# Stick-breaking attention: the order of ScalarE's and VectorE's operations inside a step

## The diff under test

In a step of ScalarE, taking step t+2's scores out of the bank and splitting off step t+1's high part move ahead of the wait for step t's subtraction and of its last exponential. In a step of VectorE, the softplus of step t+1 moves ahead of the subtraction of step t. TensorE's program, the buffers and the semaphores stay as they are.

```diff
@@ scalar engine @@
                 def step(t):
+                    if t + 2 < NSTEP:
+                        evacuate(t + 2)
                     if t + 1 < NSTEP:
                         log_part(t + 1)
+                    if t + 1 < NSTEP:
+                        high(t + 1)
                     n = steps[t][4]
                     act.wait_ge(s["tsub"], t + 1)
                     act.activation(a[:, t % 3, 0:n], a[:, t % 3, 0:n], ACT.Exp).then_inc(s["ax"], 1)
-                    if t + 1 < NSTEP:
-                        high(t + 1)
-                    if t + 2 < NSTEP:
-                        evacuate(t + 2)
@@ vector engine @@
                     if u < NU:
                         turn(u, x)
-                    exponent(t)
                     if t + 1 < NSTEP:
                         softplus(t + 1)
+                    exponent(t)
                     if u < NU:
                         turn(u, x + 1)
```

## The program it belongs to

```python
def sb_block(q_blk, qpos_blk, k, v, kpos, bias):
    z = jnp.einsum('bqhd,bkhd->bhqk', q_blk, k) * (HEAD_DIM ** -0.5)
    z = z + bias[None, :, None, None]
    mask = kpos[None, :] < qpos_blk[:, None]
    log_beta = jax.nn.log_sigmoid(z)
    log_rem = jnp.where(mask, log_beta - z, 0.0)          # -softplus(z)
    later = lax.cumsum(log_rem, axis=3, reverse=True) - log_rem
    a = jnp.where(mask, jnp.exp(log_beta + later), 0.0)
    return jnp.einsum('bhqk,bkhd->bqhd', a, v)
```

## The kernel as it stood

| | |
|---|---|
| time, median of 3 runs | 2708.78 us (2707.54 to 2709.01) |
| profiled execution: its own time, its span | 2707.54 us, 2705.8 us |
| busy in the span: TensorE, VectorE, ScalarE | 2431.7, 986.9, 855.7 us |
| first and last subtraction L1863 (start) | 1816.7 and 2466.5 us |
| one subtraction L1863, median of 144 | 0.596 us |
| one page turned L1895, mean of 172 | 0.967 us |

### One profiled run, no edit

How to read it: one execution, slowest core, us unless ns; L and a number is a source line. 1 busy time by engine, 2 the same in 40 slices (tenths; PEclk the granted TensorE clock), 3 DMA queues, 4 the chain that set the end, 5 groups by cost and what they waited for, 6 DMA issues and landing times. The chain is left out here.

```text
span 2705.8 us, 42572 instructions
## 1 busy us (share of the span) xinstructions
PE 2431.7 (90%) x17253; PEld 2019.8 (75%) x17253; DVE 986.9 (36%) x1469; ACT 855.7 (32%) x1662; POOL 191.1 (7%) x377
## 2 busy tenths in 40 slices
PE   4699999996599879999999989669999999996999
PEld 4599999895478769999999989556555555552787
DVE  5422343103321140121102210348777777753311
ACT  4321111113210041111110011336776666775200
POOL 0000000101000000000001110120111111110000
PEclk7799999988699969999999999879999999997999
DMA  5422200302343242234223120827999999974432
GB/s 171 141 74 81 81 28 23 111 22 80 140 138 105 69 143 95 87 108 135 99 95 109 43 101 1 257 93 246 371 390 387 387 384 386 395 275 136 147 93 72
DMA packets 203708, 426.34 MB, mean 158 GB/s; under 512 B 22965, under 2 KB 116257, under 8 KB 203497
## 3 DMA queue, kind: packets, MB, share of 16 engines
q1 hardware_dynamic: 193209, 387.58, 40.8%
q0 software_dynamic: 10304, 36.05, 3.6%
HBM read 361.75 MB, written 62.37 MB: 157 GB/s over the span
## 5 line engine op out<-in xcount | busy, mean ns | idle before, releaser
L80 PE MATMUL o_bank<-o_w_hi,o_y_hi 128*128 128x512 f32 x576 | 229.7, 399 | 58.8 <-DVE o_w_lo L1247 57.6
L81 PE MATMUL o_bank<-o_w_lo,o_y_hi 128*128 128x512 f32 x576 | 227.9, 396 | 0.0
L82 PE MATMUL o_bank<-o_w_hi,o_y_lo 128*128 128x512 f32 x576 | 227.6, 395 | 0.0
L80 PEld LDWEIGHTS o_bank<-o_w_hi,o_y_hi 128*128 128x128 f32 x576 | 110.3, 191 | 87.7 <-issue 47.0
L1895 DVE STREAM_TRANSPOSE b_kt<-bf_kraw 128x768 f32<-128x768 f32 x172 | 166.2, 967 | 0.0
L1371 ACT ACTIVATE i_stage<-i_bank 128x352 f32<-128x352 f32 x108 | 50.1, 465 | 347.7 <-PE i_bank L82 347.7
L2058 PEld LDWEIGHTS b_krow<-b_kt,b_qd 128*32 128x32 f32 x3072 | 104.5, 111 | 69.4 <-issue 65.7
L80 PE MATMUL i_bank<-h_hT_hi,h_w_hi 128*128 128x352 f32 x432 | 140.7, 326 | 2.1 <-PEq L75 2.1
L80 PE MATMUL i_bank<-h_hT_hi,i_w_hi 128*128 128x352 f32 x432 | 141.0, 326 | 0.0
L2005 PE MATMUL b_zbank<-bf_qh,bf_kh 128*128 128x512 f32 (+3 forms) x288 | 133.1, 545 | 8.5 <-PEq L75 8.5
L82 PE MATMUL i_bank<-h_hT_hi,i_w_lo 128*128 128x352 f32 x432 | 140.1, 324 | 0.0
(11 more groups left out here) (308 smaller groups left out, 5607.9 us busy)
## 6 DMA issues: line engine op xcount, KB each, us to landing
bf_vpage<-in_cache_sb_v_dram SPq DMA_DIRECT2D x128, 768.0 KB, 7.4
bf_kraw<-in_cache_sb_k_dram SPq DMA_DIRECT2D x172, 384.0 KB
l_w<-in_cache_sb_k_dram SPq DMA_DIRECT2D x84, 384.0 KB
o_y<-scratch_yT SPq DMA_DIRECT2D x18, 1024.0 KB, 6.6
o_w<-in_w_out_dram SPq DMA_DIRECT2D x16, 1024.0 KB
l_w<-in_w_in_sb_dram SPq DMA_DIRECT2D x8, 1536.0 KB
i_w<-in_w_in_sb_dram SPq DMA_DIRECT2D x8, 1536.0 KB
l_w<-in_cache_mem_k_dram SPq DMA_DIRECT2D x16, 512.0 KB, 4.3
```

The lines of the kernel that those rows point to most:

```text
L80: pe.matmul(out, stat_hi, mov_hi, start=first, stop=False)
L81: pe.matmul(out, stat_hi, mov_lo, start=False, stop=False)
L82: return pe.matmul(out, stat_lo, mov_hi, start=False, stop=last)
```

## Measured

New time over old: 1.0131, so slower.

| | before | changed |
|---|---|---|
| time, median | 2708.78 us | 2742.93 us (2740.48 to 2749.77) |
| ratio, 95% interval | | 1.0131 [1.0112, 1.0149] |
| span of the profiled execution | 2705.8 us | 2746.1 us |
| key units without value pages, first L2058 to first L2100 | 71.2 us | 82.2 us |
| key units and value pages, first L2100 to last L2058 | 521.1 us | 541.7 us |

The kernel became 34.2 us slower. Of the attention stage's 35.6 us more in the profiled execution, 11.0 lie in its start, 20.6 in the long stretch, 4.0 in the tail. The profiled executions took 2707.54 and 2747.85 us, so their spans differ by 40.3 us, more than the medians do.

What follows compares the result with a forecast made beforehand. TensorE was taken to bound the long stretch, busy 515.3 of 525 us. Long stretch +3, tail +3 and start +2 sum to +8 us, less rounding: 2708.8 + 7 = 2716 us, between 2700 and 2738.

Steps and rivals of the forecast that it cites:

- the price in the long stretch, +3 us: Key units with value pages: little room in TensorE's steps, so lumps of sample work break through; +3 us after at most 4 won back.
- still comes behind the same three operations: Long stretch, VectorE: the low part, 11.3 us of TensorE's waits, keeps its place behind three operations, so little gain there.
- The chain that the prediction added up: One step of 512 columns: scores 1.12, four ScalarE passes 4 x 0.65, softplus 0.69, high part 0.63, last Exp 0.63 = 5.7 us.
- The half microsecond of room: Long stretch: TensorE's steps of about 4.6 us were said to leave the chain only about half a microsecond.
- The start, +2 us forecast: Stretch without value pages: loses as much per step as the tail's long steps, over its 14 steps, +2 us.
- The tail, +3 us forecast: Tail, ScalarE busy 48.9 of 65 us: about ten long steps lose 0.3 to 0.4 us each, +3 us.
- An order of ScalarE and VectorE can win back at most the 9.7 us that TensorE idles there: Long stretch: TensorE, busy 515.3 of 525 us, sets the pace, so reordering gains at most its idle 9.7 us.

## Review

### Why the prediction was right on the side and wrong on the size

The prediction said 2716 us, between 2700 and 2738, slower being likeliest; the kernel took 2742.93 us, 34 us more than before and above the range. Its terms, +3, +3 and +2, add up to 8, of which it used 7, and the upper end of 2738 rests on none of them.

**The main cause, of which the prediction had the first half.** The change puts ScalarE's evacuation of step t+2 ahead of the logarithm of step t+1. TensorE makes the scores of t+2 only at the head of step t, so the logarithm, whose own input has been ready for a step, waits with it. Behind it follow softplus, subtraction, page turn and low part on VectorE, with the high part on ScalarE beside them, before TensorE can add the low part. With the evacuation moved to the end of ScalarE's step and all else as changed, the kernel took 2712.8 us, ratio 1.0022 to before instead of 1.0131: with the rest of the change in place, about 30 of the 34 us hang on that place of the evacuation. The second half is what stands beside it. With the evacuation moved to the head of the kernel before and nothing else changed, the time was 2718.6 us, 10 us more; with ScalarE's whole new order and VectorE's old one it was 2728.7 us; VectorE's swap, which puts the subtraction behind the late softplus, adds the last 14 us. With the logarithm put first and the evacuation second it took 2690.7 us, 52 us under the changed kernel.

**The step that failed: the price in the long stretch, +3 us.** The stretch in which key units and value pages run together took 541.7 us instead of 521.1, so that term is 20.6 us. The prediction held that on VectorE the low part "still comes behind the same three operations" and expected little there. They are the same three, softplus, subtraction and page turn, but now all three stand behind the late logarithm, the subtraction too, which ran ahead of the softplus before. With VectorE's order put back and ScalarE's left as changed, the stretch took 527.6 us: 14.1 of the 20.6 us hang on that swap (one profiled execution each). The chain that the prediction added up for a step of 512 columns, 5.7 us of scores, four ScalarE passes, softplus, high part and last Exp, misses it as well. The last Exp is not on TensorE's way to its running sums, and what is on it was left out: VectorE's subtraction of 0.68 us, its page turn of 0.97 us and the low part of 0.65 us. In the trace of one such step it is 6.51 us from the scores to the matmul of the low part, where TensorE was ready for it after 6.02 us, and TensorE's step there took 5.28 us instead of 4.52. The half microsecond of room does not follow from the prediction's numbers either: 5.7 us is longer than the step of 4.6 us that it was set against. In 500 us TensorE's waits for the low part rose from 11.3 to 35.2 us on its weight loads and from 4.7 to 20.1 us on its matmuls.

**The start, +2 us forecast, 11.0 measured.** From the first key unit to the first value page it took 82.2 us instead of 71.2. There are no value pages there to fill TensorE's steps, and a lump of work on the new tokens makes the late logarithm worse. The timeline of the changed kernel, in a step of 384 columns:

```profile
1844.91 1.30 DVE L1926 TENSOR_TENSOR b_dz<-b_dz,c_neg_new 32x32 f32<-32x32 f32 x12
...
1846.25 0.52 ACT L1826 ACTIVATE b_dz<-b_dz 32x384 f32<-32x384 f32 x1 [2.57 <-DVE b_dz L1926]
...
1846.68 0.66 ACT L1754 ACTIVATE b_soft<-b_zbank,c_rowb 128x512 f32<-128x512 f32 x1
...
1848.97 0.56 DVE L1845 SCALAR_TENSOR_TENSOR b_spl<-b_z,b_soft 128x384 f32<-128x384 f32 x1 [1.86 <-issue]
1849.44 0.42 DVE L1863 TENSOR_TENSOR b_a<-b_z,b_cbank 128x256 f32<-128x256 f32 x1
...
1849.91 0.39 PE L2032 MATMUL b_cbank<-b_spl_hi,b_before_r 128*128 128x256 f32 x1 [2.77 <-DVE b_a L1863]
```

VectorE's twelve additions hold up ScalarE, the evacuation still goes ahead of the logarithm, VectorE waits for it with the softplus, and TensorE idles 2.77 us for a subtraction that stands behind. At the same place the kernel before lost 0.32 us to the subtraction and 1.03 us to the high part. The evacuation's place matters here by itself: with it at the head and nothing else changed the start took 77.9 us, and with it last and all else as changed 73.4 us.

The clock adds to it. The whole start, in the kernel before and then in the changed one (us, PE, PEld, DVE, ACT, POOL busy, PEclk, DMA share, GB/s):

```profile
1813.90:1885.10 71.20, 64.53 (x793) 43.73 (x795) 60.06 (x127) 46.87 (x106) 11.37 (x25) 0.93 0.74 248
```

```profile
1819.60:1901.80 82.20, 70.81 (x790) 49.29 (x792) 60.17 (x127) 48.11 (x108) 11.01 (x25) 0.83 0.67 223
```

For the same instructions TensorE was busy 6.3 us longer and idle 4.7 us longer. One group of 24 matmuls out of it (start us, length us), again before and then changed:

```profile
1844.31 2.86 PE L2129 MATMUL b_vout<-b_dz,bf_vpage 32*128 32x32 f32 x24
```

```profile
1854.99 5.33 PE L2129 MATMUL b_vout<-b_dz,bf_vpage 32*128 32x32 f32 x24
```

Two slices of the changed kernel, then of the kernel before, which do not hold the same work, since the changed kernel is about 7.5 us later here:

```profile
1840.00:1850.00 10.00, 7.23 (x98) 4.17 (x97) 6.95 (x23) 5.43 (x13) 0.00 (x0) 1.00 0.52 160
1850.00:1860.00 10.00, 9.35 (x86) 8.22 (x86) 4.69 (x7) 3.89 (x9) 0.00 (x0) 0.53 0.49 159
```

```profile
1840.00:1850.00 10.00, 8.64 (x93) 6.81 (x94) 7.19 (x11) 6.83 (x14) 0.00 (x0) 0.91 0.51 160
1850.00:1860.00 10.00, 10.00 (x122) 6.04 (x120) 9.02 (x14) 7.63 (x14) 0.00 (x0) 0.92 0.58 184
```

After ten microseconds with 7.23 us of TensorE busy and that gap at their end, the granted clock of the next ten is 0.53, nearly all of them at the lower of its two levels, 1.2 GHz; before, with 8.64 us busy, it stays at 0.92. Clock and waits were not measured apart. By the busy times, up to about 6 of the 11.0 us go with the lower clock, which is an estimate, since TensorE's busy time can hold waiting too. The Trainium skill, page "TensorE: Matmul & The Clock Gate", section "What's actually happening", says that the gate goes by how busy TensorE has lately been; these rows agree, though not every pair of slices does: in the kernel before, 7.81 us busy from 1820 to 1830 us is followed by ten microseconds at 1.00.

**The tail, +3 us forecast, 4.0 measured.** Near: 64.3 us instead of 60.3. With VectorE's order put back it is 64.2 us, so here ScalarE's order makes the loss, as forecast.

**"An order of ScalarE and VectorE can win back at most the 9.7 us that TensorE idles there", in the long stretch, "and the 3.5 us of the 65 us tail": wrong.** With ScalarE in the order logarithm, evacuation, high part, Exp and VectorE swapped, the time from the first value page to the last key unit was 509.6 us instead of 521.1, the tail 55.0 us instead of 60.3, and the kernel took 18 us less than before. TensorE's busy time, whose ends the profile models, was taken as a bound. But for the same instructions of this stretch, at a granted clock of 1.00, it was 511.7 us before, 517.4 in the changed kernel and 506.0 in the faster one, so part of it was waiting; the weight loads stayed at 295.5, 294.3 and 295.7 us. In a fixed 500 us they therefore follow the pace: 282.9 us before, 270.4 in the changed kernel, 290.0 in the faster one, which is -4.4% and +2.5% against stretches that are 4.0% longer and 2.2% shorter. The Trainium skill, page "Perfetto Trace Analysis", section "Identifying the Most-Contended Engine", warns that matmul busy time does not tell how near TensorE is to its limit and names the busy share of weight loads as one of two measures to use instead. These runs agree: with matmuls busy 98.1% and weight loads 56.6% of 500 us, the same work could still be done in 2.2% less time.

**The swap on VectorE, which the prediction passed over.** It forecast little of it either way. With ScalarE in the changed order, the swap undone gave 2728.7 us, so it is worth 14 us of loss there: VectorE runs its program in order and stands still for a late logarithm with a subtraction, a page turn and the low part behind it. With the logarithm first, ahead of the evacuation, the same swap gains about 7 us (2698.0 to 2690.7 us, in intervals that just meet). Alone in the kernel before it costs 50 us (2758.8 us), by another way: Exp, high part, evacuation, logarithm, softplus and subtraction then form a closed loop of ScalarE and VectorE, 5.05 us for 512 columns. The Trainium skill, page "PSUM — Partial Sum Buffer", section "Engine vs sequencer instructions", calls the queues of ScalarE and VectorE strictly first-in, first-out; the trace agrees with it in the 2.50 us in which VectorE waits ahead of a softplus with a page turn behind it.

**What stays open.** With the evacuation moved to the end of ScalarE's step and the rest as changed, the kernel is still 0.22% [0.13%, 0.32%] slower than before. ScalarE's idle wait for the softplus, 143.6 us in 500 there, seems the reason, but that wait lies in the long stretch, which took 521.5 us against 521.1; what is lost lies in the start (73.4 against 71.2 us) and in the tail (63.2 against 60.3 us), and why was not shown. With the evacuation first, the high part ahead of Exp instead of behind it costs another 10 us (2718.6 and 2728.7 us), and that move changes more than ScalarE's idle time. The evacuation first together with VectorE's swap, and the high part left behind Exp, was not run.

### What to carry to other kernels

When engines work in step through fixed programs, an operation put earlier drags along everything behind it: ask of each moved operation what it waits for, and in which step the other engine produces that, before asking what it makes ready sooner. Order the operations of an engine by when their inputs come: here the logarithm, whose input is a step old, ahead of the evacuation, whose input is being made, and the evacuation where the engine would else wait for the softplus. Two reorderings have to be tried together and apart, since the same swap cost 50 us, cost 14 us or gained about 7 us by what stood beside it.

### What the runs showed of the hardware that was not expected

A TensorE that is shown 98.1% busy by its matmuls (490.66 of 500 us) could be sped up by over 2%: 509.6 instead of 521.1 us for the same work. TensorE's busy time for the same instructions at the same granted clock moved with the order of two other engines, from 506.0 to 517.4 us. And a change on ScalarE and VectorE alone moved TensorE's mean granted clock in the start, from 0.93 to 0.83; behind a gap of 2.77 us on TensorE, a group of 24 matmuls took 5.33 us instead of 2.86.
